# A hybrid decoder step: projecting two token tiles at a time, with the first two tiles beside the load of the input weights

**Profile.** One profiled execution on the slowest core, in us unless ns is written; L12 is line 12 of the kernel. 1 busy time (PEld: TensorE's weight loads), 2 busy tenths in 40 slices (PEclk: granted clock), 3 DMA queues, 4 the chain that ended last, 5 costly groups with the idle time before them and its releaser, 6 DMA issues.

```text
span 958.9 us, 20128 instructions; the slowest of 8 cores (949.9 to 958.9 us)
## 1 busy us (share of the span) xinstructions
PE 887.3 (93%) x7010; PEld 545.1 (57%) x7010; DVE 460.3 (48%) x690; ACT 434.1 (45%) x782; POOL 297.4 (31%) x307
## 2 busy tenths in 40 slices
PE   0559998889999999989999999999999999999996
PEld 0427766666667667566445644564456445644762
DVE  3476775667767787632114412451256224721512
ACT  2226685667766887543115512452235223521421
POOL 0014554445644455323103510251026202610220
PEclk9769998999999999999999999999999999999999
DMA  8980999999980000978565995699568865893792
GB/s 248 339 278 24 129 131 124 128 127 127 127 129 24 25 1 13 319 248 277 188 210 186 301 311 180 208 286 313 194 212 273 287 237 183 272 315 137 254 313 109
DMA packets 35845, 186.63 MB, mean 195 GB/s; under 512 B 4386, under 2 KB 5538, under 8 KB 21156
## 3 DMA queue, kind: packets, MB, share of 16 engines
q1 hardware_dynamic: 30868, 166.47, 53.1%
q0 software_dynamic: 4880, 18.88, 16.9%
HBM read 186.38 MB, written 36.70 MB: 233 GB/s over the span
## 4 chain that ended last, share of the span: by engine, by line
PE 76%; issue 7%; DMA 6%; ACT 5%; DVE 4%; POOL 1%; DVEq 0%; SPq 0%; ACTq 0%; POOLq 0%
PE ps L951 24%; PE ps L931 24%; PE ps L649 11%; DMA wf<-w_in 6%; PE ps L824 6%; PE ps L653 4%; ACT hT L1303 1%; PE ps L896 1%; POOL Sr L545 1%; DVE rt L1071 1%; DVE rt L1072 1%; PE ps L843 1%; ACT B L1339 1%; ACT B L1341 1%; PE ps L868 1%
## 5 line engine op out<-in xcount | busy, mean ns | idle before, releaser
L951 PE MATMUL ps<-wring,aT 128*128 128x512 bf16 x1088 | 240.1, 379 | 0.0
L931 PE MATMUL ps<-h2T,wring 128*128 128x384 bf16 (+1 forms) x1488 | 233.7, 317 | 0.0
L624 POOL TENSOR_TENSOR aT<-rl 128x384 bf16<-128x384 f32 (+1 forms) x96 | 83.2, 867 | 375.8 <-ACT rl L1489 375.4
L931 PEld LDWEIGHTS ps<-h2T,wring 128*128 128x128 bf16 x1488 | 144.3, 98 | 81.5
L951 PEld LDWEIGHTS ps<-wring,aT 128*128 128x128 bf16 x1088 | 105.9, 98 | 125.3
L649 PE MATMUL ps<-hT,win 128*128 128x128 bf16 x2176 | 144.0, 228 | 34.3 <-ACT hT L1303 14.4
L649 PEld LDWEIGHTS ps<-hT,win 128*128 128x128 bf16 x2176 | 134.6, 103 | 42.8 <-issue 42.6
L1489 ACT ACTIVATE rl<-ps 128x384 f32<-128x384 f32 (+1 forms) x192 | 89.7, 473 | 141.5 <-PE ps L931 138.4
L653 PE MATMUL ps<-win,hT 128*128 128x512 bf16 x544 | 136.1, 396 | 10.5 <-DVE win L1003 10.5
L1204 DVE TENSOR_TENSOR aT<-rl 128x384 bf16<-128x384 f32 (+1 forms) x96 | 62.1, 650 | 115.3 <-ACT rl L1489 114.3
L653 PEld LDWEIGHTS ps<-win,hT 128*128 128x128 bf16 x544 | 51.1, 100 | 72.1 <-issue 19.7
(11 more groups left out here) (136 smaller groups left out, 1100.5 us busy)
## 6 DMA issues: line engine op xcount, KB each, us to landing
wring<-wu_s SPq DMA_DIRECT2D x48, 1024.0 KB, 5.6
wring<-wd_s SPq DMA_DIRECT2D x48, 1024.0 KB, 9.0
wf<-w_in SPq DMA_DIRECT2D x16, 1024.0 KB, 10.9
xt<-x SPq DMA_DIRECT2D x17, 512.0 KB, 11.7
Xb<-x SPq DMA_DIRECT2D x17, 512.0 KB, 9.4
y<-Xb SPq DMA_DIRECT2D x17, 512.0 KB, 9.1
wu_s<-w_up POOLq DMA_DIRECT2D x8, 1024.0 KB, 21.0
wd_s<-w_down POOLq DMA_DIRECT2D x8, 1024.0 KB, 25.8
```

What stands on the lines that cost most here:

```text
L624: g.tensor_tensor(out=aT[:, f, 0:n], in0=rl[m % 4][:, 0:n], in1=rl[m % 4][:, 0:n], op=ALU.mult).then_inc(g_aT, 1)
L931: mm = pe.matmul(ps[bank][:, 0:n], lhsT=wup[w % NR][:, kc, (f % 4) * 128:(f % 4 + 1) * 128], rhs=h2T[:, kc, 0:n], start=kc == 0, stop=kc == 7)
L951: mm = pe.matmul(ps[2 * l + half], lhsT=aT[:, 4 * q + f, l * 128:(l + 1) * 128], rhs=wdn[w % NR][:, f, half * 512:(half + 1) * 512], start ...
```

**Timings so far.**

| what | before |
|---|---|
| median of three executions | 959.99 us |
| the profiled execution's own time | 960.42 us |
| its span on the slowest core (page) | 958.9 us |
| TensorE busy | 887.3 us (93%) |
| 128-column projections of the mixer (L649), busy | 144.0 us, x2176 |
| 512-column projections of the mixer (L653), busy | 136.1 us, x544 |
| VectorE / ScalarE / GpSimd busy | 460.3 / 434.1 / 297.4 us |
| wait on the loads of `w_in` in the chain that ended last | 6% |

**Computes.**

```python
h    = rmsnorm(x, norm_mix_w)
rq, rk, rv, rg, hq, hf, hi, hg = split(h @ w_in)         # 8 x 512 columns
rq, rk = rotary(rq), rotary(rk) * 128**-0.5
o_r, s_ret = chunk_gla(rq, rk, rv, log_gamma)            # fixed decay per head
f    = lb + (1 - lb) * sigmoid(hf)
o_h, s_hg  = chunk_gla(silu(hq) * 128**-0.5, 1 - f, hi, log(f))   # decay per feature, chunks of 64
o    = concat(head_rmsnorm(o_r) * silu(rg), head_rmsnorm(o_h) * silu(hg))
x    = x + o @ w_out
x    = x + square(relu(rmsnorm(x, norm_ffn_w) @ w_up)) @ w_down   # 1024 -> 4096 -> 1024
y    = rmsnorm(x, final_norm_w)                          # both states are outputs too
```

**Patch.** The mixer takes tiles 0 to 15 in pairs. In groups 5, 4, 3 and 7 a matmul has the two tiles of the pair as 256 moving columns, so a unit of 16 such matmuls gives two heads of both tiles in one PSUM bank; tile 16 keeps the old form. `hT` now lies in `ogT`, one place per tile. Tiles 0 and 1 are projected together, group by group, while the weights arrive (`LOAD_ORDER`). From then on a step s projects eight units: in an even step groups 5 and 4 of the pair (s, s+1), in an odd step groups 3 and 7 of the pair (s-1, s), and in both the groups 0, 1, 2 and 6 of tile s. Between them stand the small matmuls of tile s-2, where before they were those of the tile just before. The small matmuls of tile 15, which before stood between the projections of tile 16, stand between the first output projections. Buffers of the gated recurrence are doubled, and `lastP` holds the chunk-end decays, taken by a small extra ScalarE instruction. Of the 16 casts of `w_in`, ScalarE does six (`CAST_ACT`) and VectorE ten. The rotary table comes in per pair instead of as one load.

```diff
+LOAD_ORDER = (5, 4, 0, 1, 2, 6, 3, 7)
+CAST_ACT = (5, 7, 9, 11, 13, 15)
...
+        qtP = [A(f"qtP{k}", [4, 2, 128], BF16) for k in range(2)]
+        ktP = [A(f"ktP{k}", [4, 2, 128], BF16) for k in range(2)]
+        lastP = [A(f"lastP{k}", [4, 2, 2], F32) for k in range(2)]
...
+        hT = ogT
...
+        ORDER = [(cb, i) for cb in LOAD_ORDER for i in range(2)]
+        STEP = {}
+        for s_ in range(2, 17):
+            if s_ == 16:
+                units = [(cb, 16) for cb in CB_ORDER]
+            else:
+                i_ = s_ // 2 * 2
+                units = [(cb, i) for cb in ((3, 7) if s_ % 2 else (5, 4)) for i in (i_, i_ + 1)] + [(cb, s_) for cb in (0, 1, 2, 6)]
+            STEP[s_] = units
+            ORDER += units
+        bank_of = {(i, cb): RING[k % 3] for k, (cb, i) in enumerate(ORDER)}
+        last_use = {ORDER[k]: ORDER[k - 3] for k in range(3, len(ORDER))}
...
-                    sp.wait_ge(v_win, n - 3)
-                sp.dma_start(out=wf[n % 4], in_=w_in[CB_ORDER[n // 2], :, 4 * (n % 2):4 * (n % 2) + 4, :]).then_inc(d_wf[n % 4], 16)
+                    done = [k for k in range(n - 3) if (k in CAST_ACT) == (n - 4 in CAST_ACT)]
+                    sp.wait_ge(a_win if n - 4 in CAST_ACT else v_win, len(done))
+                sp.dma_start(out=wf[n % 4], in_=w_in[LOAD_ORDER[n // 2], :, 4 * (n % 2):4 * (n % 2) + 4, :]).then_inc(d_wf[n % 4], 16)
...
             load_x_mixer(0)
-            for n in range(4):
+            load_win(0)
+            load_x_mixer(1)
+            for n in range(1, 6):
                 load_win(n)
-            load_x_mixer(1)
-            load_consts(((gtab, gtab_d), (masks, masks_d), (scanm, scanm_d), (nwT, nwT_d), (epsr[0:2], epsr_d), (rowm, rowm_d), (cs, cs_d)), d_cst)
-            for n in range(4, 16):
+            load_consts(((gtab, gtab_d), (masks, masks_d), (scanm, scanm_d), (nwT, nwT_d), (epsr[0:2], epsr_d), (rowm, rowm_d)), d_cst)
+            load_cs(0)
+            for n in range(6, 9):
                 load_win(n)
-            for i in range(2, NT):
+            load_x_mixer(2)
+            for n in range(9, 12):
+                load_win(n)
+            load_x_mixer(3)
+            for n in range(12, 16):
+                load_win(n)
+            load_cs(1)
+            for i in range(4, NT):
                 load_x_mixer(i)
+                if i % 2 == 0:
+                    load_cs(i // 2)
...
-            def proj(i, n):
-                cb = CB_ORDER[n]
+            def proj(cb, i):
                 bank = bank_of[i, cb]
+                n = CB_ORDER.index(cb)
                 if i == 0:
-                    pe.wait_ge(v_win, 2 * n + 2)
-                if n == 0:
-                    pe.wait_ge(a_hT, i + 1)
-                if n >= 3:
-                    pe.wait_ge(FREE[CB_ORDER[n - 3]], i + 1)
-                elif i >= 1:
-                    pe.wait_ge(FREE[CB_ORDER[n + 5]], i)
-                if cb in (3, 4, 5, 7):
+                    m = 2 * LOAD_ORDER.index(cb) + 2
+                    acts = len([k for k in CAST_ACT if k < m])
+                    pe.wait_ge(v_win, m - acts)
+                    if acts:
+                        pe.wait_ge(a_win, acts)
+                if cb == 5:
+                    pe.wait_ge(a_hT, min(i // 2 * 2 + 2, NT))
+                if (cb, i) in last_use:
+                    cb0, i0 = last_use[cb, i]
+                    pe.wait_ge(FREE[cb0], i0 + 1)
+                if cb in (3, 4, 5, 7) and i < 16:
+                    for k in range(2):
+                        h = 2 * (i % 2) + k
+                        for kc in range(8):
+                            mm = pe.matmul(ps[bank][:, 256 * k:256 * k + 256].rearrange("p (i t) -> p i t", i=2),
+                                           lhsT=win[n][:, kc, h * 128:(h + 1) * 128], rhs=hT[:, i // 2 * 2:i // 2 * 2 + 2, kc, :],
+                                           start=kc == 0, stop=kc == 7)
+                elif cb in (3, 4, 5, 7):
                     for h in range(4):
                         for kc in range(8):
-                                                        mm = pe.matmul(PS4(bank)[:, h, :], lhsT=win[n][:, kc, h * 128:(h + 1) * 128], rhs=hT[i % 2][:, kc, :],
+                            mm = pe.matmul(PS4(bank)[:, h, :], lhsT=win[n][:, kc, h * 128:(h + 1) * 128], rhs=hT[:, i, kc, :],
                                            start=kc == 0, stop=kc == 7)
                 else:
                     for kc in range(8):
-                        mm = pe.matmul(ps[bank], lhsT=hT[i % 2][:, kc, :], rhs=win[n][:, kc, :],
+                        mm = pe.matmul(ps[bank], lhsT=hT[:, i, kc, :], rhs=win[n][:, kc, :],
                                        start=kc == 0, stop=kc == 7)
                 mm.then_inc(p_cb[cb], 1)
...
+            for cb, i in ORDER[0:16]:
+                proj(cb, i)
+                if (cb, i) == (6, 1):
+                    h_transposes(2)
+                elif (cb, i) == (3, 1):
+                    h_transposes(3)
+            for s in range(2, 17):
+                j = s - 2
+                units = STEP[s]
+                proj(*units[0])
+                qk_transposes(j)
+                proj(*units[1])
+                kt_transposes(j)
+                scores_ret(j)
+                proj(*units[2])
+                scores_hg(j)
+                update_ret(j)
+                proj(*units[3])
+                out_ret(j)
+                update_hg(j, 0)
+                proj(*units[4])
+                if s + 2 < NT:
+                    h_transposes(s + 2)
+                proj(*units[5])
+                sums_ret(j)
+                out_hg(j)
+                update_hg(j, 1)
+                proj(*units[6])
+                sums_hg(j)
+                proj(*units[7])
...
-            out_proj(0, 0)
-            qk_transposes(NT - 1)
-            kt_transposes(NT - 1)
-            out_proj(0, 1)
-            scores_ret(NT - 1)
-            out_proj(0, 2)
-            scores_hg(NT - 1)
+            first_out_proj(0, 0)
+            qk_transposes(15)
+            kt_transposes(15)
+            first_out_proj(0, 1)
+            scores_ret(15)
+            first_out_proj(1, 0)
+            scores_hg(15)
+            update_ret(15)
+            first_out_proj(1, 1)
+            out_ret(15)
+            update_hg(15, 0)
+            first_out_proj(2, 0)
+            sums_ret(15)
+            out_hg(15)
+            update_hg(15, 1)
+            first_out_proj(2, 1)
+            sums_hg(15)
+            qk_transposes(16)
             h2_transposes(0, 0)
+            kt_transposes(16)
+            scores_ret(16)
+            scores_hg(16)
             h2_transposes(0, 1)
...
+            for s in range(2, 17):
+                j = s - 2
+                first_half = s % 2 == 0
+                copy_qkT(j)
+                if first_half:
+                    decay(s)
+                mask_ret(j)
+                copy_ktmh(j)
+                if first_half and s < 16:
+                    decay(s + 1)
+                mask_hg(j)
+                state_ret(j)
+                state_hg(j, 0)
+                gated_ret(j)
+                if first_half:
+                    scan(s)
+                    rotary(s, 0)
+                    kt_qt(s)
+                    rotary(s, 1)
+                    if s < 16:
+                        scan(s + 1)
+                else:
+                    kt_qt(s)
+                    rotary(s, 0)
+                    rotary(s, 1)
+                state_hg(j, 1)
+                gated_hg(j)
+                values_ret(s)
+                if s + 3 < NT:
+                    normed(s + 3)
...
+                if i < 16:
+                    if i >= 4:
+                        a.wait_ge(g_Sh, 4 * (i // 2) - 4)
+                    ends = B3[i % 2].rearrange("p (h i c t) -> p h i c t", h=2, i=2, c=2)[:, :, :, :, 63]
+                    a.activation(out=lastP[i // 2 % 2][:, 2 * (i % 2):2 * (i % 2) + 2, :, :], in_=ends, func=AF.Exp)
+                a.activation(out=B2[i % 2], in_=B3[i % 2], func=AF.Exp).then_inc(a_e1, 1)
                 a.wait_ge(a_e1, i + 1)
-                a.activation(out=B3, in_=B3, func=AF.Exp, scale=-1.0).then_inc(a_e2, 1)
+                a.activation(out=B3[i % 2], in_=B3[i % 2], func=AF.Exp, scale=-1.0).then_inc(a_e2, 1)
...
+            for s in range(2, 17):
+                j = s - 2
+                if s > 2:
+                    a.preload_act_table_set("silu_and_others")
+                    copy_vph(s - 1)
+                if s == 16:
+                    tanh_f(16)
                     cast_hg(j - 1, 1)
-                silu_q(i)
-                silu_g(i)
-                silu_gh(i)
+                    silu_q(16)
+                    silu_g(16)
+                    silu_gh(16)
+                else:
+                    one, other = (tanh_f, silu_q) if s % 2 == 0 else (silu_g, silu_gh)
+                    i = s // 2 * 2
+                    one(i)
```

(227 more changed lines are left out.)

172 lines of the change are left out of this document (81 added, 91 removed).

**Forecast.** It took input-weight loads to bound the first 70 us, then TensorE and waits inside a tile. Terms: 3 (width) + 12 (tile 1) + 21 (lag) - 6 (tile 15) = 30 us gained; forecast 930 us, range 914 to 950 us.

**Effect.** Faster: a run takes 1.6% less time than it did.

The changed kernel takes 944.34 us (median of four, 942.61 to 945.76) against 959.99 us for the kernel before; the ratio is 0.9839, with a 95% interval of 0.9809 to 0.9869. It is 16 us faster.

What follows compares the result with a forecast made beforehand.

Steps and rivals of the forecast that it cites:

- The wider matmul alone buys little: Projections of 16 tiles: 8 matmuls of 512 columns take 1.90 us against 1.95 us for 32 of 128; gain 3 us.
- The lag takes waits away: Gated recurrence, small matmuls two tiles behind: scores no longer wait for the step just before; 1.4 us in 15 steps, 21 us.
- The stall of 3.14 us: TensorE in the kernel before: taken as scores of the gated recurrence waiting for work of the step just before.
- The 17.9 us a tile: Tile time from x624 matmuls in 50 us at 223 a tile; half its difference to 20.7 us was counted as gain.
- Tile 1 under the loads: Start of the kernel: eight units of tile 1's projections, 15 us, move under weight loads; some 3 us back, net 12 us.
- Tile 15's small matmuls behind the projections: End of the mixer: tile 15's small matmuls now stand behind the projections, costing 4 to 6 us back.
- The way to the other side: Even steps: ScalarE and VectorE carry both tiles' work, 23 us in half of the steps; about 966 us; slower: 0.08.

**Why the prediction was right in direction, and what it had wrong.**

Forecast were 930 us with a range of 914 to 950 us; 944.34 us came, inside the range, with half the gain: 16 instead of 30 us. That it lies inside is in part luck: the largest term came out near its size by another mechanism than the one forecast. The main cause of the gain: **TensorE no longer stands still in the middle of its runs while the MLP's weights are staged** (copied from DRAM to DRAM at a DMA share of 1.00). Six such gaps and the slow matmuls behind them cost the kernel before 18.8 us of the 302 us that its tiles 2 to 16 took. With the 256-column matmuls split into 128-column ones again, and the pairs, the order and the lag of two tiles kept, gaps were back, the same steps took 12.9 us more, and the kernel took 958.6 us, 15 us more than one with wide matmuls run beside it. With the kernel before unchanged but for its staging, spread to one piece per tile, the gaps were gone and each tile took 18.88 us; the kernel gained 6 us only (957.49 against 963.7 us), since the staging that was left held up later loads. What TensorE waited for were its own instructions: the gaps stood 512 instructions apart, to the instruction, and each ended 2.2 to 3.3 us after a packet of 256 instructions (16 KB) began to pass in TensorE's own instruction queue. Wide matmuls halve the instructions of four of the eight projections, so a step asks for 318 matmuls and weight loads in 18.95 us instead of 446 in 18.88 us.

That the packets were late is measured: before the change those that end the gaps begin to pass when TensorE has 0 to 61 instructions left, with the staging spread when it has 151 to 251 left. That they were late for want of room in the DMA queues is inferred from this and from the DMA share, 1.00 against 0.52; how long a packet waited in its queue is in no row. A run with the wide matmuls and two satisfied waits ahead of each, as many instructions but no more weight loads, was to separate the two: the waits cost 120 ns a pair and stretched the steps, so it didn't, and the even distance of 512 instructions had to.

The Trainium skill, page "Runtime: NRT & Kernel Launch", section "Instruction fetch mechanics", says that an engine's instructions are refilled in 16 KiB blocks of 256 by a DMA queue of its own, and that the cost is "mostly hidden". The block agrees with this case (2048 instructions fewer, 8 packets fewer); hidden it was not, where staging held the DMA share at 1.00.

Point by point:

- *"The wider matmul alone buys little", 3 us.* By its own speed that was right: pairs of steps behind the staging differ by 0.27 us with wide and narrow matmuls, 2 us in all. What was missed is that fewer instructions count where instructions come late. With the narrow matmuls put back, the fifteen steps took 12.9 us more: the largest effect of the change, in the term called small.
- *The lag takes waits away, 1.4 us in each of 15 steps, 21 us.* The sum came out near (18.8 us for width and lag together, 24 forecast), for the wrong reason. The stall of 3.14 us was read as scores waiting for the step just before; it cut a group of four like matmuls after the third, where the program waits for nothing. An undisturbed step is no shorter than before, 18.95 against 18.88 us, and the lag without the wide matmuls left gaps. It left fewer, though: some 6 of the 18.8 us stayed gained, by what in the new order isn't shown. The 17.9 us a tile, worked out from a count of matmuls in a 50 us window, was an artefact of where the window cut; the distance between the starts of two like units, 18.88 us, would have shown it.
- *Tile 1 under the loads, 12 us net.* 7.55 us, and by an estimate some 4 us of that are the small matmuls of tile 0, which stood between tile 1's projections and now stand in step 2 (18.88 us a tile, less eight units of about 1.8 us and the transposes); at the other end they come back as tile 15's. The last cast ended at 79.5 instead of 70.0 us. It stood in ScalarE's queue behind the square of tile 4, which landed at 73.6 us, and a table load; but put ahead of them it still waited for its piece to land at 74.3 us, and the unit behind began only 1.2 us earlier. The rest is the load itself: a wait for a cast on VectorE held the last loads back to about 61.6 us, where before they were on their way at 57.4 us, since VectorE now has two first tiles' work between its casts; that is read from the chains and not tried.
- *Tile 15's small matmuls behind the projections, 4 to 6 us back.* 8.54 us. Between the first output projection and the full-width MLP, TensorE is now busy for 28.3 instead of 23.0 us, with the 55 small matmuls of tile 15 added, and idle for 5.9 instead of 2.7 us; this term was read from the traces alone and not tried.
- *The way to the other side*, even steps of 23 us that ScalarE and VectorE bound: it didn't come. The rows show 18.95 us a step on average, with waits of 0.6 us a pair.

The chain that ended last in the kernel after, around the end of the load (start us, us, what):

```profile
60.59 0.48 DVE win L1100
...
62.50 11.13 DMA xt<-x
...
75.68 1.28 ACT L1573
...
77.60 1.94 ACT win L1445 x3
79.78 7.07 PE ps L713 x48
```

And TensorE's waits in the timeline of the kernel after, between the first output projections and the MLP:

```profile
382.72 0.22 PE L807 MATMUL ps<-ATh,vph 128*128 128x128 bf16 x1 [1.34 <-ACT Sbh L1540]
...
389.16 0.38 PE L760 MATMUL ps<-qkT 128*128 128x128 bf16 x4 [1.86 <-DVE qkT L1108]
...
390.48 0.38 PE L768 MATMUL ps<-qtT,ktT 128*128 128x128 bf16 x4 [0.94 <-DVE ATm L1119]
...
393.01 5.28 PE L978 MATMUL ps<-h2T,wring 128*128 128x256 bf16 x24 [1.69 <-ACT h2T L1670]
```

Together 5.8 us; between the same two points of the kernel before, the waits are 2.7 us.

**What to carry to other kernels.**

An idle gap that cuts a run of like matmuls, where the program waits for nothing, need not be a data dependence: look at the DMA share of the stretch, at the instruction queue's packets and at the number of instructions from gap to gap before moving work about. Where a stretch keeps the DMA queues full, fewer and wider TensorE instructions can gain time that their own speed doesn't show, and so can spreading the transfers, if they don't then land in the way of later ones. Measure a step by the distance between the starts of two like units, not by counts in a window.

**What the runs showed of the hardware.**

TensorE's instructions pass through the DMA engines in packets of 16 KB, 256 instructions, and under staging at a DMA share of 1.00, asking for 23.6 matmuls and weight loads a microsecond, TensorE stood still for 0.5 to 3.1 us at a time, once in 512 instructions; with 16.8 a microsecond, or at a DMA share of 0.52, it did not. After a 3.00 us gap a unit of 32 matmuls took 3.17 instead of 1.95 us; the mean granted clock from 150 to 200 us was 0.90 before, 1.00 after. Matmuls of 128 and of 256 moving columns cost nearly the same per column (1.95 and 1.91 us for the same unit), so twice as many weight loads cost next to nothing. Two waits on semaphores that have long reached their values, put ahead of a matmul and its weight load, cost TensorE 120 ns, not nothing.
